# Sixteen staging buffers, conversions in small portions, earlier stores and a split decay chain in a hybrid attention layer

### Which function is being tuned?

```python
h = rms_norm(x, g_pre)
qa, ka, va, za, qb, kb, vb, zb, lr, gate_a, gate_b = split(h @ w_in)      # 1024 -> 5648
oa = diff_attention(qa, ka, va, lam, slopes)     # 4 heads x 2 maps, causal, ALiBi
ya = (rms_norm(oa, g_sub_a) * (1 - lam_init) * silu(za)) @ w_up_a
glog = log_sigmoid(lr @ w_alpha + b_alpha) / 16
ob = gla_chunked(qb * 64**-0.5, kb, vb, glog)    # state = exp(glog) * state + k^T v ; o = q state
yb = (rms_norm(ob, g_sub_b) * silu(zb)) @ w_up_b
y = sigmoid(gate_a) * ya + sigmoid(gate_b) * yb
return x + rms_norm(y @ w_out, g_post)
```

### Which lines change?

- Staging: 16 buffers instead of 8; the other eight lie in the half of V for tiles 4 to 7, so the constant column of that half is written at stage 3.
- Conversions: a new fetch converts pending pieces only down to 3 instead of 1, a reload converts none; instead, after each finished matmul chain, `tick` emits up to four conversions of the piece that is next to be used.
- Stores: from stage 0 on, a converted piece is stored after four ticks, not when its slot is refilled.
- The decay chain (ln, two scans, two pairs of exps, copies and products) goes in five units (it was two) spread between the GLA projections.
- Tiles 0 and 1: the squares of the row statistics write into PT instead of hb, and the units of the four row blocks are ordered so that each block is processed in turn.
- In up projections 2 to 4 the two halves' products alternate; the final sum of a row block is emitted one matmul chain later, except in the last tile.

```diff
-        dma_names = (["stg%d" % i for i in range(8)] + ...
+        dma_names = (["stg%d" % i for i in range(16)] + ...
...
-        stgK = [KT[:, i // 2, 2048 + (i % 2) * 1024:2048 + (i % 2 + 1) * 1024].bitcast(F32) for i in range(8)]
+        V_up = V[:, 16:32, :, :].rearrange("p a b c -> p (a b c)")
+        stgK = ([KT[:, i // 2, 2048 + (i % 2) * 1024:2048 + (i % 2 + 1) * 1024].bitcast(F32) for i in range(8)]
+                + [V_up[:, i * 1024:(i + 1) * 1024].bitcast(F32) for i in range(8)])
...
-            def finish():
-                for c in convs:
-                    conv(*c)
-                owed[slot] = lambda: P.op("sp", lambda e: e.dma_start(out=wsc[pid], in_=base), ...
-            return finish
+            def owe():
+                owed[slot] = [0, lambda: P.op("sp", lambda e: e.dma_start(out=wsc[pid], in_=base), ...
+            return [lambda c=c: conv(*c) for c in convs] + [owe]
...
         def flush(keep):
             while len(pend) > keep:
-                pend.pop(0)[1]()
+                for f in pend.pop(0)[1]:
+                    f()
+
+        calm = [False]
+
+        def tick():
+            if pend and pend[0][0] <= wst["acq"]:
+                for _ in range(4):
+                    if pend[0][1]:
+                        pend[0][1].pop(0)()
+                if not pend[0][1]:
+                    pend.pop(0)
+            if calm[0]:
+                for slot in list(owed):
+                    owed[slot][0] += 1
+                    if owed[slot][0] > 3:
+                        owed.pop(slot)[1]()
...
             if slot in owed:
-                owed.pop(slot)()
+                owed.pop(slot)[1]()
             if pid not in wst["seen"]:
                 wst["seen"].add(pid)
-                flush(1)
+                flush(3)
                 pend.append((i, conv_piece(pid, slot)))
             else:
-                flush(max(len(pend) - 1, 0))
                 P.op("sp", lambda e: e.dma_start(out=wring[:, slot, :], in_=wsc[pid]), reads=[f"wsc{pid}"],
...
                     if last:
                         evict(st["b"])
                         bank_give(st["b"])
+                        tick()
...
-            act(lambda e: e.activation(out=hb[g % 2][:], in_=ap, func=AF.Square, accum_out=ss[:, g:g + 1]),
-                keys, [f"hb{g % 2}", f"ss{g}"])
+            scrap, skeys = (PT[t][:].rearrange("p a b -> p (a b)"), [f"PT{t}_0", f"PT{t}_1"]) if t < 2 else (hb[g % 2][:], [f"hb{g % 2}"])
+            act(lambda e: e.activation(out=scrap, in_=ap, func=AF.Square, accum_out=ss[:, g:g + 1]),
+                keys, skeys + [f"ss{g}"])
...
-                units += ua + ub
+                    ups[0] += ua
+                    ups[1] += ub
+                units += ups[0] + ups[1] if p_ == 0 else ups[0][0:1] + ups[1][0:1] + ups[0][1:] + ups[1][1:]
...
-                    if hh == 0 and s > 0:
+                    if hh == (0 if t + 1 == ntiles else 1) and s > 0:
                         u = then(u, lambda s=s: fin(s - 1))
...
+            if t < 2:
+                return [st[0], nm[0], st[1], tr[0], nm[1], st[2], tr[1], nm[2], st[3], tr[2], nm[3], tr[3]]
             return [st[0], st[1], nm[0], nm[1], none, tr[0], st[2], tr[1], st[3], nm[2], nm[3], none, tr[2], tr[3]]
...
-            mid = [w(0.26, alpha(0)), w(0.26, alpha(1)), z(soft), z(decay)]
-            gproj = u_lr + vbu[0:2] + mid[0:1] + vbu[2:4] + mid[1:3] + vbu[4:6] + mid[3:4] + vbu[6:] + zbu + qku
+            gproj = (u_lr + vbu[0:2] + [w(0.26, alpha(0)), w(0.26, alpha(1))] + vbu[2:4] + [z(soft)] + vbu[4:6] + [z(scan, 0)] + vbu[6:8]
+                     + [z(scan, 1), z(decay, 0)] + zbu[0:2] + [z(decay, 1)] + zbu[2:4] + [z(decay2)] + zbu[4:] + qku)
```

More of the change, by code:

```diff
@@ L242, in _build @@
         poa = [PSM(f"oa{i}", [128, 512], F32) for i in range(3)]
-        dma_names = (["stg%d" % i for i in range(8)] + ["wst%d" % i for i in range(NPIECE)] + ["wld%d" % i for i in range(NPIECE)]
+        dma_names = (["stg%d" % i for i in range(16)] + ["wst%d" % i for i in range(NPIECE)] + ["wld%d" % i for i in range(NPIECE)]
                      + ["cstA", "cstB", "cstC"] + ["x%d" % i for i in range(7)] + ["st0", "st1", "st2"])
@@ L349, in setup_small, with ones_col @@
                                           op=ALU.mult), ["ztmp", "smalls"], ["wlr"])
+            ones_col(0)
+        def ones_col(half):
             for hd in range(4):
-                dve(lambda e, hd=hd: e.tensor_copy(out=V[:, :, hd, 128], in_=eft[:, hd:hd + 1].to_broadcast([128, 4 * ntiles])),
-                    ["eft"], ["Vz"])
-        stgK = [KT[:, i // 2, 2048 + (i % 2) * 1024:2048 + (i % 2 + 1) * 1024].bitcast(F32) for i in range(8)]
+                dve(lambda e, hd=hd: e.tensor_copy(out=V[:, 16 * half:16 * half + 16, hd, 128], in_=eft[:, hd:hd + 1].to_broadcast([128, 16])),
+                    ["eft"], [f"Vz{half}"] + [f"stg{i}" for i in range(8, 16) if half == 1])
+        V_up = V[:, 16:32, :, :].rearrange("p a b c -> p (a b c)")
+        stgK = ([KT[:, i // 2, 2048 + (i % 2) * 1024:2048 + (i % 2 + 1) * 1024].bitcast(F32) for i in range(8)]
+                + [V_up[:, i * 1024:(i + 1) * 1024].bitcast(F32) for i in range(8)])
+        NSTG = len(stgK)
         sctr = [0]
@@ L358, in stage_load @@
         def stage_load(src_ap, split):
-            i = sctr[0] % 8
+            i = sctr[0] % NSTG
             sctr[0] += 1
@@ L437, in conv_piece @@
                         convs.append((base[:, k * 1024 + hh * 512:k * 1024 + (hh + 1) * 512], stgK[i], i, wk(k * 2 + hh), None, 0.5))
-            def finish():
-                for c in convs:
-                    conv(*c)
-                owed[slot] = lambda: P.op("sp", lambda e: e.dma_start(out=wsc[pid], in_=base), reads=[wk(n) for n in range(4)],
-                                          writes=[f"wsc{pid}"], dma=f"wst{slot}")
-            return finish
+            def owe():
+                owed[slot] = [0, lambda: P.op("sp", lambda e: e.dma_start(out=wsc[pid], in_=base), reads=[wk(n) for n in range(4)],
+                                              writes=[f"wsc{pid}"], dma=f"wst{slot}")]
+            return [lambda c=c: conv(*c) for c in convs] + [owe]
         QKV = ["QA0", "QA1", "KA0", "KA1", "VA0", "VA1"]
@@ L602, in ev_k @@
             dve(lambda e: e.tensor_copy(out=KT[:, j, t * T:(t + 1) * T], in_=BANK[b][:, :]),
-                [b], [f"KT{j}_{t}"] + ([f"stg{i}" for i in range(8)] if t == 4 else []))
+                [b], [f"KT{j}_{t}"] + ([f"stg{i}" for i in range(NSTG)] if t == 4 else []))
         def ev_v(t, s, b):
@@ L646, in soft, with scan, decay, decay2 @@
                     act(lambda e, c=c: e.activation(out=gl[c], in_=gl[c], func=AF.Ln, bias=1.0, scale=1.0), [f"s{c}"], [f"s{c}"])
[L647 to L654, removed]
+            def scan(c):
+                dve(lambda e: e.tensor_tensor_scan(out=cum[c], data0=rmask[:, :], data1=gl[c], initial=0.0,
+                                                   op0=ALU.mult, op1=ALU.add), [f"s{c}", "rmask"], [f"s{2 + c}"])
+            def decay(c):
+                act(lambda e: e.activation(out=eb[c], in_=cum[c], func=AF.Exp, scale=-1.0 / 16.0), [f"s{2 + c}"], [f"s{4 + c}"])
+                act(lambda e: e.activation(out=cum[c], in_=cum[c], func=AF.Exp, scale=1.0 / 16.0), [f"s{2 + c}"], [f"s{2 + c}"])
+            def decay2():
                 for c in range(2):
@@ L684, in u_glaproj @@
             qku = fm_chunk(t, SEQ_G[4:6], ev_qk)
-            return u_lr, alpha, soft, decay, vbu, zbu, qku
+            return u_lr, alpha, soft, scan, decay, decay2, vbu, zbu, qku
         def g_khat():
@@ L792, in u_e @@
                     units += gates
+                ups = [[], []]
                 for j in range(2):
@@ L938, in stage_units @@
                 units = first + body + u_f(t - 1)
-            u_lr, alpha, soft, decay, vbu, zbu, qku = u_glaproj(t)
-            mid = [w(0.26, alpha(0)), w(0.26, alpha(1)), z(soft), z(decay)]
-            gproj = u_lr + vbu[0:2] + mid[0:1] + vbu[2:4] + mid[1:3] + vbu[4:6] + mid[3:4] + vbu[6:] + zbu + qku
+            u_lr, alpha, soft, scan, decay, decay2, vbu, zbu, qku = u_glaproj(t)
+            gproj = (u_lr + vbu[0:2] + [w(0.26, alpha(0)), w(0.26, alpha(1))] + vbu[2:4] + [z(soft)] + vbu[4:6] + [z(scan, 0)] + vbu[6:8]
+                     + [z(scan, 1), z(decay, 0)] + zbu[0:2] + [z(decay, 1)] + zbu[2:4] + [z(decay2)] + zbu[4:] + qku)
             if t >= 1 and t + 1 < ntiles:
@@ L979, in emit_pv @@
                     mm(poa[i_ // 3][:, lo:lo + 129], PT[pp][:, m, a * 128:(a + 1) * 128], V[:, kb, h, 0:129],
-                       kb == 0 and i_ in (0, 4, 6), False, [f"PT{pp}_{m}", f"V{kb}", "Vz"], [f"a{i_ // 3}"], skip_group_check=True)
+                       kb == 0 and i_ in (0, 4, 6), False, [f"PT{pp}_{m}", f"V{kb}", f"Vz{kb // 16}"], [f"a{i_ // 3}"], skip_group_check=True)
             if r >= 1:
@@ L1080, in _build @@
         run_units(tm_chunk([0, 1] if two else [0], QKV[4:6], ev_v))
```

(3 more changed lines are left out.)

### Where does the old version spend its time?

One profiled execution on the slowest core, in us unless ns is written; L12 is line 12 of the kernel. 1 busy time (PEld: TensorE's weight loads), 2 busy tenths in 40 slices (PEclk: granted clock), 3 DMA queues, 4 the chain that ended last, 5 costly groups with the idle time before them and its releaser, 6 DMA issues.

```text
span 1597.8 us, 27753 instructions; the slowest of 8 cores (1585.8 to 1597.8 us)
## 1 busy us (share of the span) xinstructions
PE 1409.7 (88%) x10576; PEld 740.3 (46%) x10576; DVE 710.4 (44%) x1449; ACT 851.3 (53%) x1714; POOL 465.4 (29%) x469
## 2 busy tenths in 40 slices
PE   5877698699899988999789998899998999988888
PEld 2334344344455544555445554455554555544443
DVE  4557645552655344523545234453224541242434
ACT  4363345134544556355654665655668557667632
POOL 2035322343334321423214222043211340220441
PEclk9989899899999999999999999999999999999999
DMA  8868676533552336133541234522235322225023
GB/s 256 261 184 243 197 220 210 173 104 109 173 171 80 119 125 205 54 106 100 169 128 55 95 103 127 164 67 80 82 104 159 106 64 70 79 83 157 27 76 109
DMA packets 75437, 207.43 MB, mean 130 GB/s; under 512 B 7984, under 2 KB 26672, under 8 KB 75312
## 3 DMA queue, kind: packets, MB, share of 16 engines
q1 hardware_dynamic: 75312, 205.66, 41.6%
HBM read 173.12 MB, written 32.51 MB: 129 GB/s over the span
## 4 chain that ended last, share of the span: by engine, by line
PE 66%; DVE 12%; ACT 10%; DMA 5%; POOL 3%; issue 3%; SPq 0%; DVEq 0%; POOLq 0%; ACTq 0%
PE ps_q L270 32%; PE ps_f L270 20%; PE ps_oa L270 12%; ACT sb_PT L968 4%; DMA sb_KT<-w_in 2%; DVE sb_scr L846 2%; DMA wsc<-sb_wring 1%; ACT sb_junk L864 1%; ACT sb_ztmp L617 1%; DVE sb_scr L867 1%; DVE sb_rz L994 1%; DVE sb_wring L377 1%; DMA sb_xb<-x 1%; DVE sb_tmpo L996 1%; DVE sb_qtT L675 1%
## 5 line engine op out<-in xcount | busy, mean ns | idle before, releaser
L968 ACT ACTIVATE sb_PT<-ps_q 128x512 bf16<-128x512 f32 (+3 forms) x700 | 363.3, 566 | 235.4 <-PE ps_q L270 164.8
L270 PE MATMUL ps_oa<-sb_V,sb_PT 128*128 128x129 bf16 x4224 | 344.7, 221 | 15.9 <-ACT sb_PT L968 8.2
L270 PEld LDWEIGHTS ps_oa<-sb_V,sb_PT 128*128 128x128 bf16 x4224 | 285.1, 98 | 142.7 <-issue 35.7
L968 ACT ACTIVATE sb_PT<-ps_f 128x512 bf16<-128x512 f32 (+3 forms) x452 | 245.0, 566 | 166.5 <-PE ps_q L270 87.7
L270 PE MATMUL ps_q<-sb_hT,sb_wring 128*128 128x512 bf16 x1112 | 277.1, 385 | 12.0 <-ACT sb_hT L595 6.0
L813 POOL TENSOR_TENSOR sb_yT<-sb_scr 128x512 bf16<-128x512 f32 x64 | 81.2, 1269 | 391.5 <-DVE sb_scr L811 389.6
L270 PE MATMUL ps_f<-sb_hT,sb_wring 128*128 128x512 bf16 x680 | 168.8, 383 | 7.5 <-DVE sb_qtT L675 3.2
L270 PE MATMUL ps_q<-sb_QT,sb_KT 64*128 64x512 bf16 (+3 forms) x700 | 156.9, 365 | 17.2 <-DVE sb_yT L618 4.1
L270 PE MATMUL ps_q<-sb_wring,sb_hT 128*128 128x512 bf16 x584 | 153.2, 398 | 16.4 <-DVE sb_eblast L656 4.3
L270 PEld LDWEIGHTS ps_q<-sb_hT,sb_wring 128*128 128x128 bf16 x1112 | 100.3, 98 | 130.8 <-issue 42.3
L270 PE MATMUL ps_f<-sb_QT,sb_KT 64*128 64x512 bf16 (+3 forms) x452 | 127.2, 364 | 13.0 <-DVE sb_yT L618 2.6
(11 more groups left out here) (171 smaller groups left out, 1831.4 us busy)
## 6 DMA issues: line engine op xcount, KB each, us to landing
sb_wring<-wsc SPq DMA_DIRECT2D x204, 512.0 KB, 3.6
sb_xb<-x SPq DMA_DIRECT2D x60, 512.0 KB, 5.6
sb_KT<-w_in SPq DMA_DIRECT2D x88, 256.0 KB, 7.5
out<-sb_scr SPq DMA_DIRECT2D x32, 512.0 KB, 3.5
wsc<-sb_wring SPq DMA_DIRECT2D x30, 512.0 KB, 7.5
sb_KT<-w_out SPq DMA_DIRECT2D x16, 256.0 KB, 7.1
sb_KT<-w_up_a SPq DMA_DIRECT2D x8, 256.0 KB, 7.4
sb_KT<-w_up_b SPq DMA_DIRECT2D x8, 256.0 KB, 7.9
```

What stands on the lines that cost most here:

```text
L270: P.op("pe", lambda e: e.matmul(out=out_, lhsT=lhsT, rhs=rhs, start=start, stop=stop, **kw), reads=reads, writes=writes)
L968: act(lambda e, pp=pp, m=m, c0=c0, b=b, cbias=cbias: e.activation(out=PT[pp][:, m, c0:512], in_=BANK[b][:, c0:512], func=AF.Exp, bias=cbia ...
```

### How long did it take before?

| what | value |
|---|---|
| time, median of 3 runs | 1598.61 us (1595.65 to 1601.07) |
| profiled execution, its own time | 1599.34 us |
| its span | 1597.8 us |
| spans of the 8 cores | 1585.8 to 1597.8 us |
| PE (TensorE matmul) busy | 1409.7 us, 88% |
| ACT, DVE, POOL busy | 851.3, 710.4, 465.4 us |
| chain that ended last: PE, DVE, ACT, DMA, POOL, issue | 66%, 12%, 10%, 5%, 3%, 3% |
| DMA moved | 207.43 MB, mean 130 GB/s |

### What did the forecast say?

TensorE was taken to bound the kernel, busy 1409.7 of 1597.8 us. Gains of 5, 8, 13, 4 and 3 us made 33, less about 5 for late conversions: net 28 us, so 1571 us, range 1548 to 1592.

### What happened to the run time?

New time over old: 0.9916, so faster.

| | before | after |
|---|---|---|
| time, median | 1598.35 us (4 runs) | 1584.51 us (1583.33 to 1587.8, 4 runs) |
| ratio | | 0.9916, 95% interval 0.9900 to 0.9931 |
| span of the slowest core | 1597.8 us | 1582.8 us (core 4) |
| median span of the eight cores | 1594.6 us | 1574.7 us |

The kernel became faster by 13.8 us. In the two profiled executions the median core gained 19.9 us and the slowest one 15.0.

The account below looks back on a forecast made before the run.

Parts of the forecast that it names:

- four scratch stores and the x load behind them: From 255.93 us they run one behind the other, TensorE waiting for normalised rows behind them; early stores take this off the chain.
- waits for normalised rows: Waits of TensorE for the normalised rows behind the scratch stores and x load: 21.0 us in three waits.
- the first gap: TensorE idle 14.8 us at 160 to 200 us; 8 us of it counted as gain.
- the second: TensorE's idle time around 240 to 320 us; 13 us of it counted as gain.
- the clock: Granted clock of about 0.84 over 50 us of work in the slices 160 to 200 and 280 to 320: 4 us gain.
- late conversions: Second piece of each two-piece product in the first 320 us is converted when needed: about 5 us lost.
- The strong rival: Conversions too late throughout, most of 24 later first-use pieces stalling TensorE 1.94 us each: 47 us, 1612 us; slower given 0.09.
- deeper buffering at 40 to 80 us: Sixteen buffers double the transfers in flight; DMA engines already 0.87 busy at 40 to 80 us, so only 5 us gain.
- The decay chain: Splitting it takes at most the 4.3 us wait of TensorE for eblast; 3 us counted as gain.

### Why was the prediction wrong about the size?

The prediction was 1571 us, 28 us faster; the kernel took 1584.5 us, 13.8 us faster, inside the range of 1548 to 1592.

**The main cause of the gain was found.** The prediction said that four scratch stores and the x load behind them hold TensorE around 256 to 288 us, because a store is issued only when its slot is refilled, and that the early stores take that away. Stage 1 (from the first exp of tile 1 to the first exp of tile 2), where this lies, fell from 201.2 to 181.1 us (median core); with the early stores alone undone it took 197.0 us. (Medians here and below are over cores whose mean granted clock was at least 0.969.) So undoing the early stores takes back 15.9 of the 20.1 us, and they work through the one issuing queue: its waits for scratch stores were 40.2 to 46.9 us per core before, 42.5 to 49.4 with the stores late again, and 8.7 to 13.6 in the changed kernel. Of the 21.0 us of waits for normalised rows, which the prediction put behind that x load, only one of 9.4 us stood there; it is gone. The others were in the prologue.

The prediction's terms for this region, 8 us for the first gap, 13 for the second, 4 for the clock, less 5 for late conversions, made 20 us, and stage 1 gained 20.1. The sum fits better than its parts can be tested: with eight buffers instead of sixteen stage 1 took 7.2 us more, which with the 15.9 is more than the whole, so the parts overlap. The clock was not tested alone; on core 5 the granted clock over stage 1 rose from 0.89 to 0.96, and TensorE's busy time there fell from 160.0 to 151.1 us for as many matmuls (992 and 990).

**Late conversions cost about what was said.** They were put at 5 us; the waits of TensorE for freshly converted weights in the first 320 us rose from 3.3 to 7.3 us (slowest cores; 3.8, 1.8, 0.9 and 0.8 after). The strong rival, 47 us of them, did not come: the conversions spread ahead of use were mostly done in time.

**The prologue was mis-signed.** The prediction gave 5 us to deeper buffering at 40 to 80 us. The stretch to the first exp became 2.8 us longer instead. On core 4 TensorE did more between 40 and 74 us, 158 matmuls instead of 130, but it had done only 99 instead of 128 by 40 us. The squares of the fifth row block, from which its rows are normalised, come later on ACT. Before and after, core 4:

```profile
22.77 1.04 ACT L568 ACTIVATE sb_hb<-sb_scr 128x1024 bf16<-128x1024 f32 x1
```

```profile
28.57 1.04 ACT L589 ACTIVATE sb_PT<-sb_scr 128x1024 bf16<-128x1024 f32 x1
```

After the change two conversions into the weight ring stand before them, and ACT idles 5.25 us until the first of these can start; before, it squared ahead of the conversions for which it had to wait. TensorE's waits for normalised rows in the prologue grew from 14.9 to 18.8 us. Depth itself is not to blame: with eight buffers (and the earlier conversion that they need) these squares come at 28.32 us on the same core, and the prologue took 80.6 us, 3.2 us more again. Whether the new row order or the converting in portions puts the conversions first, no run separated.

**The failed step is a term that the sum lacked: the later final sum.** The diff moves the final sum of a row block behind one more matmul chain, and the prediction passed over it. That sum frees an x buffer, so the next x loads start later and ACT waits for them (6.1 us on the slowest core, nothing before). With the sum early again and all else as changed, the median core ended at 1564.4 instead of 1574.7 us, 10.3 us earlier (8.7 us over all executions), and the slowest at 1571.4 instead of 1582.8 us; the later sum alone, put into the kernel before, made it slower by a ratio of 1.0085 (1.0049 to 1.0120): the executions in which every core kept at least 0.969 took a median of 1607.55 us (5) against 1598.55 (14). So some 9 to 10 us of the expected gain were given back here. The reservation: the median time with the sum early, 1583.31 us, does not show it, since some cores ran at a mean clock of 0.96 in four of five runs; the profiled run, where none did, took 1572.96 us. Whether that kernel itself brings on the lower clock was not tested.

**The decay chain was mis-sized.** It was put at 3 us, out of at most 4.3 us for one wait for the last decay column; a second line of the same profile was passed over:

```profile
PE ps_f L270 <- DVE sb_eblast L656: 4.0, 2, 3.8
```

Undone in the changed kernel it cost 10.7 us (1585.4 against 1574.7); alone in the kernel before it brought 12.3 us by cores, 9.5 over all executions, though its run times leave the ratio at 0.9932 to 1.0001; the four executions in which every core kept at least 0.969 took a median of 1589.15 us, against those 1598.55. The waits for the last decay column fell by 5.5 us and those of the products with V for the exps by 3; the rest was not located.

**The account.** In the profiled executions: stage 1 -20.1, prologue +2.8, stage 0 -0.6, stages 2 to 7 -2.1 (1259.6 to 1257.5 us), together -20. The last, small number is two large ones against each other: some 10 us from the split decay chain and some 9 to 10 us lost to the later sum. Over all executions the median core gained 16.2 us (1591.85 to 1575.65), so almost 4 of the 20 belong to the two executions that were profiled. The other 2.4 us between 16.2 and the measured 13.8 are that the slowest core gained less than the median one. Against the predicted 28 us, the later sum took some 9 to 10 us and the prologue 8 that were not counted, and the decay chain gave some 7 more than said, which leaves about 17.

### What carries over to other kernels?

Where all transfers are issued in order from one queue, as here, a store that is issued only when its buffer is refilled holds up what stands behind it, here even an x load that has nothing to do with it: issue it as soon as its data is ready, some work behind the producer. And when a step that frees a buffer is moved, follow the buffer to the load that waits for it: one matmul chain of delay (1.9 us) is small, but it comes with every row block, and here it cost some 9 to 10 us. Go through every hunk of a diff that moves a release, also where it looks like tidying up.

### What did the runs show of the hardware?

The granted clock stayed for long stretches between its two levels of 1.2 and 2.4 GHz, on pairs of cores. Windows of the kernel with late stores, two of core 5 and one of core 7, which is on the same die:

```profile
200.00:270.00 70.00, 64.53 (x332) 28.82 (x331) 36.25 (x72) 38.09 (x78) 16.07 (x16) 0.80 0.69 213
292.00:358.00 66.00, 63.81 (x389) 31.65 (x388) 36.48 (x73) 15.02 (x30) 30.21 (x30) 0.81 0.31 107
```

```profile
292.00:358.00 66.00, 61.48 (x441) 32.06 (x440) 37.74 (x77) 20.83 (x41) 30.40 (x31) 1.00 0.32 110
```

TensorE of core 5 was busy for 64.53 of 70 us and its mean granted clock was 0.80, although it had hardly idled; from 292 to 358 us it was busy for 63.81 of 66 us at 0.81, core 7 for 61.48 at the full clock. Stage 1 of core 5 took 208.0 us, against a median of 197.0 us for the cores whose mean clock was at least 0.969. In the Trainium skill, "TensorE: Matmul & The Clock Gate" (section "Seeing it yourself") names a peak-current limit that takes a whole die to 13/16 of the clock. The level fits; the extent doesn't: cores 4 and 5 had mean clocks of 0.956 and 0.961, and cores 6 and 7 of the same die 0.972 and 0.973 in the same execution.

For a while the transfers leave depth little to add. A window of the changed kernel, core 5, in the middle of stage 1:

```profile
179.00:227.30 48.30, 40.62 (x226) 19.13 (x224) 27.72 (x58) 24.74 (x55) 13.61 (x11) 0.91 0.98 293
```

The DMA engines are 0.98 busy at 293 GB/s there. Over the whole of stage 1 on this core they are 0.70 busy, so that holds for this stretch and not for the stage; no run tried more than sixteen buffers.
